# Two output-projection blocks driven in turns by generators, in a hybrid decoder layer

## What was changed

```diff
--- before.py
+++ after.py
@@ -887,25 +887,44 @@
                     S.dma(wrow[0].t[:], nw_d[1:2, :].partition_broadcast(128), writes=[wrow[0]])
                     xts = [sb(ph, "xt%d" % i, [128, D], F32) for i in range(2)]
                     hts = [sb(ph, "ht%d" % i, [128, D], F32) for i in range(2)]
-                    sq = sb(ph, "sq", [128, D], BF16)
-                    xn = sb(ph, "xn", [128, D], BF16)
+                    sqs = [sb(ph, "sq%d" % i, [128, D], BF16) for i in range(2)]
+                    xns = [sb(ph, "xn%d" % i, [128, D], BF16) for i in range(2)]
                     sss = [sb(ph, "ss%d" % i, [128, 4], F32) for i in range(2)]
                     wdma(Wo, w_out, 8, 0, 1024)
                     ffn_weights(0)
-                    for ob in range(NOB):
-                        xt, ht, ss = xts[ob % 2], hts[ob % 2], sss[ob % 2]
+
+                    def dblock(ob):
+                        par = ob % 2
+                        xt, ht, ss, sq, xn, pT = xts[par], hts[par], sss[par], sqs[par], xns[par], psb[par]
+                        pool = [psf[3 * par], psf[3 * par + 1], psf[3 * par + 2]]
                         S.dma(xt.t[:], xl[(OB0 + ob) * 128:(OB0 + ob + 1) * 128, :], writes=[xt])
                         for half in range(2):
-                            ps = nps()
+                            ps = pool[half]
                             for m in range(8):
                                 S.op("pe", lambda m=m: P.matmul(ps.t[:, :], lhsT=(mixA if m < 4 else mixB).t[:, (ob * 4 + m % 4) * 128:(ob * 4 + m % 4 + 1) * 128], rhs=Wo.t[:, m * 1024 + half * 512:m * 1024 + (half + 1) * 512], start=(m == 0), stop=(m == 7)), reads=[mixA, mixB, Wo], writes=[ps])
                             S.op("dve", lambda: V.tensor_tensor(out=ht.t[:, half * 512:(half + 1) * 512], in0=ps.t[:, :], in1=xt.t[:, half * 512:(half + 1) * 512], op=ALU.add), reads=[ps, xt], writes=[ht])
+                            yield
                         if ob >= 1:
                             S.dma(out_d[(ob - 1) * 128:ob * 128, :], ht.t[:], reads=[ht], writes=[outblk[ob - 1]], owner=ht, is_output=True)
                             dst3, src3 = hnT3[:, :, 2 + (ob - 1) * 128:2 + ob * 128], None
                         else:
-                            dst3, src3 = hnT3[:, :, 0:2], psb[ob % 2].t[:, :].rearrange("p (k t) -> p k t", k=8)[:, :, 126:128]
-                        norm_from(ht, sq, ss, xn, psb[ob % 2], hnT, dst3, src3)
+                            dst3, src3 = hnT3[:, :, 0:2], pT.t[:, :].rearrange("p (k t) -> p k t", k=8)[:, :, 126:128]
+                        S.op("act", lambda: A.activation(out=sq.t[:], in_=ht.t[:], func=AF.Square), reads=[ht], writes=[sq])
+                        S.op("dve", lambda: V.reduce_sum(out=ss.t[:, 0:1], in_=sq.t[:], axis=AX.X), reads=[sq], writes=[ss])
+                        yield
+                        S.op("act", lambda: A.activation(out=ss.t[:, 1:2], in_=ss.t[:, 0:1], func=AF.Ln, bias=EPS, scale=1.0 / D), reads=[ss], writes=[ss])
+                        yield
+                        S.op("act", lambda: A.activation(out=ss.t[:, 2:3], in_=ss.t[:, 1:2], func=AF.Exp, scale=-0.5), reads=[ss], writes=[ss])
+                        S.op("dve", lambda: V.scalar_tensor_tensor(out=xn.t[:], in0=ht.t[:], scalar=ss.t[:, 2:3], in1=wrow[0].t[:], op0=ALU.mult, op1=ALU.mult), reads=[ht, ss, wrow[0]], writes=[xn])
+                        yield
+                        for k in range(8):
+                            S.op("pe", lambda k=k: P.transpose(out=pT.t[:, k * 128:(k + 1) * 128], in_=xn.t[:, k * 128:(k + 1) * 128], identity=identb), reads=[xn, cb], writes=[pT])
+                        src = pT.t[:, :].rearrange("p (k t) -> p k t", k=8) if src3 is None else src3
+                        S.op("act", lambda: A.activation(out=dst3, in_=src, func=AF.Copy), reads=[pT], writes=[hnT])
+                        yield
+
+                    for ob in range(0, NOB, 2):
+                        drive([dblock(ob), dblock(ob + 1) if ob + 1 < NOB else None])
                 S.barrier()
                 with contextlib.ExitStack() as ph:
                     set_psum(ph, 8, 0)
```

## What the kernel has to compute

```python
# per layer; h is (4, 4096, 1024) float32
proj = rms_norm(h, norm1_w) @ w_in
...
o_a = rms_norm(gated_delta_rule(q_a, k_a, v_a, g_a, beta_a), dn_norm_w) * silu(dz)
o_b = rms_norm(diff_attention(q_b, k_b, v_b, lam), df_subln_w) * (1.0 - lam_init)
mix = concat([o_a, o_b], axis=-1)
h = h + mix @ w_out
u = causal_dwconv(rms_norm(h, norm2_w) @ w_up, ffn_conv_w, ffn_conv_b)
gate, up = split(u, 2, axis=-1)
h = h + (silu(gate) * up) @ w_down
```

## Baseline

| | |
|---|---|
| median of 2 runs | 3724.66 us (3723.43 to 3725.88) |
| profiled execution, its own time | 3730.84 us |
| span of its slowest core (core 5) | 3729.4 us |
| spans of the 8 cores | 3710.7 to 3729.4 us |
| mean granted TensorE clock of the cores | 0.730 to 0.733 |
| busy on core 5: PE, DVE, ACT, POOL | 2345.9, 1957.1, 1694.8, 145.6 us |
| matmuls of the output projection (core 5), first and last start | 2913.8, 3102.3 us |

### Its profile

The page is one execution under the profiler, slowest core; times in us unless marked ns, Lnnn a source line. Parts: engine busy times, 40 slices in busy tenths (PEclk is TensorE's granted clock), DMA queues, the critical chain, the costliest instruction groups (busy, mean ns, idle before and its releaser), DMA issues.

```text
span 3729.4 us, 45349 instructions; the slowest of 8 cores (3710.7 to 3729.4 us)
## 1 busy us (share of the span) xinstructions
PE 2345.9 (63%) x11232; PEld 1282.4 (34%) x11232; DVE 1957.1 (52%) x3884; ACT 1694.8 (45%) x3274; POOL 145.6 (4%) x605
## 2 busy tenths in 40 slices
PE   1466665656665565763445547888876357982698
PEld 0346553535444353551122212222221123431243
DVE  2455554555645555543444446777776234770576
ACT  2343434343443534323434346888886124550454
POOL 0000000000000000000000000000000000111111
PEclk9565667565665756656677777977888678996899
DMA  4000000000000000003110000000001661215121
GB/s 99 13 11 23 1 23 1 23 1 12 12 1 23 1 12 1 1 20 76 32 45 26 26 20 1 1 1 1 1 1 26 118 136 51 91 50 114 22 91 68
DMA packets 36832, 119.10 MB, mean 32 GB/s; under 512 B 4192, under 2 KB 4192, under 8 KB 36576
## 3 DMA queue, kind: packets, MB, share of 16 engines
q1 hardware_dynamic: 25344, 89.44, 7.3%
q0 software_dynamic: 11232, 26.76, 4.9%
HBM read 117.77 MB, written 25.17 MB: 38 GB/s over the span
## 4 chain that ended last, share of the span: by engine, by line
PE 47%; DVE 16%; ACT 16%; issue 12%; DMA 7%; ACTq 0%; DVEq 0%; POOL 0%; POOLq 0%; SPq 0%
PE psf L309 9%; PE psf L933 7%; ACT PT L836 4%; PE psf L569 4%; PE psf L851 3%; PE psf L964 3%; PE psf L557 3%; PE psf L835 3%; PE psf L562 3%; PE psf L901 2%; PE psf L313 2%; DMA Wup<-w_up 2%; DVE xn L295 2%; DVE ss L292 2%; DMA Wdn<-w_in 2%
## 5 line engine op out<-in xcount | busy, mean ns | idle before, releaser
L836 ACT ACTIVATE PT<-psf 128x512 bf16<-128x512 f32 (+1 forms) x960 | 426.3, 671 | 39.5 <-PE psf L835 32.6
L946 DVE SCALAR_TENSOR_TENSOR acc<-ustg,pp,acc 128x512 f32<-128x512 f32 x352 | 244.9, 748 | 218.2 <-POOL ustg L941 109.6
L933 PE MATMUL psf<-hnT,Wup 128*128 128x512 bf16 x1408 | 312.0, 382 | 34.5 <-ACT acc L938 34.5
L851 PE MATMUL psf<-PT,Vd 128*128 128x512 bf16 (+1 forms) x960 | 296.8, 386 | 15.7 <-DVE PT L839 14.1
L309 PE MATMUL psf<-xnT,Wdn 128*128 128x512 bf16 x832 | 262.9, 487 | 31.3 <-ACT rsb L422 19.5
L845 DVE TENSOR_TENSOR PaP<-PaP,PT 128x512 bf16<-128x512 bf16 (+1 forms) x600 | 226.6, 385 | 51.7 <-ACT PT L836 21.1
L835 PE MATMUL psf<-qTd,kTd 64*128 64x512 bf16 (+1 forms) x960 | 224.2, 387 | 5.2 <-DVE qTd L761 3.6
L933 PEld LDWEIGHTS psf<-hnT,Wup 128*128 128x128 bf16 x1408 | 136.4, 97 | 208.2 <-issue 46.6
L292 DVE TENSOR_REDUCE ss<-sq 128x1 f32<-128x1024 bf16 x64 | 78.0, 1219 | 245.4 <-ACT sq L291 245.3
L569 PE MATMUL psf<-Qs,Ls 128*128 128x128 f32 x768 | 181.0, 389 | 29.6 <-ACT Ls L563 28.3
L563 ACT ACTIVATE Ls<-psf 128x512 fp32r<-128x512 f32 x192 | 113.4, 595 | 182.8 <-PE psf L557 181.1
(11 more groups left out here) (194 smaller groups left out, 4005.4 us busy)
## 6 DMA issues: line engine op xcount, KB each, us to landing
xt<-xl SPq DMA_DIRECT2D x81, 512.0 KB, 3.9
out<-ht SPq DMA_DIRECT2D x48, 512.0 KB, 3.1
ht<-out SPq DMA_DIRECT2D x32, 512.0 KB, 5.9
Wup<-w_up POOLq DMA_DIRECT2D x32, 352.0 KB, 4.7
Wd<-w_down POOLq DMA_DIRECT2D x22, 256.0 KB, 4.2
Wdn<-w_in POOLq DMA_DIRECT2D x8, 514.0 KB, 7.0
Wdf<-w_in POOLq DMA_DIRECT2D x8, 384.0 KB, 5.7
posi<-posl SPq DMA_DIRECT2D x8, 256.0 KB, 4.2
```

What stands on the lines that cost most here:

```text
L836: S.op("act", lambda: A.activation(out=pt.t[:, off:N], in_=ps.t[:, off:N], func=AF.Exp, scale=0.125), reads=[ps], writes=[pt])
L851: S.op("pe", lambda: P.matmul(pO.t[:, off:N], lhsT=Vd.t[:, kb * 512 + hp * 128:kb * 512 + (hp + 1) * 128], rhs=pt.t[:, off:N], start=first ...
L933: S.op("pe", lambda k=k: P.matmul(ps.t[:, :], lhsT=Wup.t[:, k * 2816 + lc * 128:k * 2816 + (lc + 1) * 128], rhs=hnT.t[:, k * 2050 + 2 + tt ...
L946: S.op("dve", lambda w=w, wc=wc, j=j: V.scalar_tensor_tensor(out=acc[w].t[:], in0=ustg[w].t[:, j:j + 512], scalar=pp.t[:, wc + j:wc + j + ...
```

## Timing with the edit

The kernel now needs 0.95% less time.

The changed kernel takes 0.9905 of the time of before (95% interval 0.9879 to 0.9931): of 3724.66 us that is 35 us less, between 26 and 45. In the profiled executions the spans of the eight cores run from 3667.7 to 3684.7 us, against 3710.7 to 3729.4; the medians of the eight are 3682.7 and 3718.3 us, 35.6 apart. Apart from executions in which the cores of a die run at a lower granted clock and take longer, this median lies between 3674 and 3687 us from one execution of the changed kernel to another. Small differences between variants are therefore read from the stage itself. The ratios given with the experiments rest on another, more scattered set of executions of the kernel before; they have wide intervals and are not to be set beside 0.9905.

A forecast was written before the change was run, and what follows sets the result against it. The prediction took the serial Wup and Wd loads, not the paired blocks (compute ending near 3055 us, 55 us earlier), to bound the output-projection stage: end near 3068 us, 42 us saved, 3683 us, range 3667 to 3699.

The forecast's parts named there:

- The pace of the blocks: Output-projection stage: a pair closes at about 16 us, 8 us a block; eight pairs and a lone 11.5 us block make about 140 us.
- The two halves of the reasoning: Output-projection pairs: 32 matmuls in a row take about 9 us instead of 11.6; the first block's norm runs partly under the second's matmuls.
- The run of 32 matmuls: TensorE in the output projection: a pair's matmuls, issued in a row, need about 9 us instead of 11.6, helped by the high clock.
- the first scaling: Norm of a pair: behind both evictions, both sums and the second Ln, it (1.29 us) starts some 4 us behind the last matmul.
- the pace of before: Output-projection loop before the change: 12.1 us a block, 5.79 us of it matmuls; 17 blocks make the stage's whole 196 us.
- the end of the stage would pass from the blocks to the weight loads: Barrier behind the output projection: compute alone would end near 3055 us, but Wup and Wd loads set the end near 3068 us.
- The size: Whole kernel: 42 us saved, to 3683 us, with nothing changed behind the barrier.
- some us: Wup and Wd loads: denser x and out traffic slows them by this, from landing near 3060 us to a stage end near 3068.
- The way to a slower kernel: Weight loads: x and out traffic stretches each of 27 to over 7.5 us, barrier near 3125 us, kernel 3740 us; slower 0.01.

## Looking back

### Why the time came out as forecast, and where the forecast was off

**The main cause.** The kernel is 35 us faster because the 17 output-projection blocks are issued two at a time: a block takes 8 us of the critical path instead of 11.5. With the same generator, buffers and banks but one block at a time the kernel took 1.0009 of the time of before (196.5 us in the stage, against 196.8), so the order in the queues is all of it. On core 0 a pair takes 15.8 us where two blocks took 22.8: of the 7 us between them some 5 are idle time of TensorE, which now comes once a pair instead of once a block, and 1.8 are shorter matmuls (two runs of 16 took 10.4 us, one of 32 takes 8.6). The blocks would give 58 us (196.6 to 138.1 us from the stage's first matmul to the end of its last copy); the loads of the FFN's weights, which the barrier waits for, take 21 of them back, and 38 us are left in the stage.

**The pace of the blocks, about 16 us a pair and 140 us in all, was right.** 15.9 us (the mean of four pairs on core 0) and 138.1 us were measured. The two halves of the reasoning hold separately. The run of 32 matmuls was put at about 9 us for a pair, since TensorE reaches the high clock once and stays there (in one pair of core 0 four matmuls took 1.9 us twice and 1.03 to 1.05 us from then on); it took 8.6 us on average on core 0, and with matmuls in pairs but norms one behind the other 9.05 and 9.19 us in two pairs. In that variant a pair took 20.2 to 20.5 us on average, and the kernel's median span was 18 us below before. Turn-taking norms bring the pair from there to 15.9 us. The gap that stays was read from the queues: both evictions (the additions of x) and both sums stand ahead of the first scaling, which was forecast to start some 4 us behind the last matmul. On core 0 the last matmul's result is taken up at 2965.59 us and the scaling starts at 2969.24, 3.7 us later, and TensorE is idle for 5.19 us until the transposes.

What the forecast took for the pace of before was too high, since it was read from one block: 12.1 us, with 5.79 us of matmuls. The blocks of that core take 10.7 to 12.5 us, 11.5 on average, and their matmuls 4.5 to 6.2, 5.2 on average; 17 times 12.1 us would be 206 and not the 196 us that the forecast names. So the longer run saves TensorE 1.8 us a pair and not the 2.6 that were read off (11.6 to 9). The forecast itself does not rest on it, since its end was added up from the pace of after.

**That the end of the stage would pass from the blocks to the weight loads was right, and it is the point that decided the forecast.** A sum over the blocks alone gives 55 us or more. The trace of before shows the other limit in one row: the last piece of Wd is issued at 3055 us, 55 us before the stage ended, in a series where each piece waits for the one before. Whatever the blocks save beyond that is lost. With the barrier freed of Wd the FFN started right behind the last copy, 20.6 us sooner than in the changed kernel; so the loads, and nothing else, held it.

**The size was a little off.** 42 us were forecast and 35 measured, with an interval, 26 to 45, that holds both. In the stage the FFN starts 38 us sooner, so about 4 us were missed there; 2 us more are a later start of the stage in the profiled executions, from stages whose code is the same. The term that was too small is the stretch of the loads by the denser traffic of x and out: the forecast gave it "some us" (8 on the core it was read from), and it is 13 (144.2 to 157.3 us from the first issue to the last, medians of the cores). All of that lies in Wup, whose series grew from 88 to 102 us; the series of Wd took 56 us before and 55 after, as its last pieces run when the blocks are done. The view of DMA issues shows the crowding. Its columns: tile and source, queue, count, size, median us from issue to landing. First the kernel before, 2909 to 3061 us, then the changed one, 2909 to 3069 us, both on core 5:

```profile
out<-ht SPq DMA_DIRECT2D x12, 512.0 KB, 4.7
xt<-xl SPq DMA_DIRECT2D x12, 512.0 KB, 5.8
Wup<-w_up POOLq DMA_DIRECT2D x16, 352.0 KB, 5.4
Wd<-w_down POOLq DMA_DIRECT2D x11, 256.0 KB, 4.7
```

```profile
out<-ht SPq DMA_DIRECT2D x16, 512.0 KB, 3.9
xt<-xl SPq DMA_DIRECT2D x15, 512.0 KB, 6.6
Wup<-w_up POOLq DMA_DIRECT2D x15, 352.0 KB, 6.1
Wd<-w_down POOLq DMA_DIRECT2D x11, 256.0 KB, 4.4
```

Loads of x and Wup are slower after, on every core: x at 6.6 to 8.7 us against 4.6 to 6.2, Wup at 5.3 to 6.3 against 5.0 to 5.4. Stores of out are slower on some cores only, and Wd on none by more than 0.1 us. A load of x at 8.7 us still fits under a pair of 16 us, and on seven of eight cores VectorE never waits for it; each piece of Wup adds 0.7 us here, 0.8 on average over the cores (medians), to a series that nothing hides any more. The Trainium skill, in "DMA: Bandwidth & Descriptors", section "Issuing engines are not separate DMA queues", says that transfers issued by different engines run on the same 16 DMA engines and interleave; these rows agree, since loads of Wup, issued by GpSimd, lengthen when SyncE's traffic grows denser (5.4 to 6.1 us).

**The way to a slower kernel,** loads stretched to over 7.5 us a piece, did not come: 157.3 us from the first to the last issue, for 26 pieces, are 6.0 us each, against 5.5 before.

### What to carry to other kernels

When blocks of a serial loop are interleaved, sum the queues for the new pace, and then look for what else the barrier behind the loop waits for: what had 50 us to spare may be next, and its last row in the old trace bounds the gain. A series of loads in which each waits for the one before is late by its waits long before the DMA engines are full (157 us as a series, some 70 us together), but letting it all go at once takes bandwidth from the loads that the loop needs each turn (VectorE waited for x 10.4 us at one time, and the blocks took 14 us longer). Taking such a load out of the barrier is not enough either if work of the next stage stands behind its issues in the same queue.

### What was not expected of the hardware

In GpSimd's queue, compute stands behind DMA issues that wait: with the barrier freed of Wd, a copy of 0.18 us on GpSimd, whose input was there at 3055.1 us, ran at 3067.49 us, behind three issues that waited 9.0, 4.0 and 4.0 us for the transfer before them. With the barrier in place this was hidden, and it cost some 10 of the 20.6 us that leaving Wd out of the barrier gave back.
